# Products of the identity ahead of six waits of TensorE, in a decoder layer on eight cores

### What does this kernel compute?

```python
def layer(x, c, conv_prev, g_mix, w_ada, b_ada, w_in, g_v, w_s, b_s, w_conv, w_out, g_ffn, w_ff1, w_ff2):
    mod = jax.nn.silu(c) @ w_ada + b_ada                           # (B, 6*D), D = 1024
    sh1, sc1, gt1, sh2, sc2, gt2 = [m[:, None, :] for m in jnp.split(mod, N_MOD, axis=-1)]
    h = rmsnorm(x, g_mix) * (1.0 + sc1) + sh1
    u, v, bg, cg, hin = jnp.split(h @ w_in, [512, 1024, 1536, 2048], axis=-1)
    u = jax.nn.gelu(u)
    v = rmsnorm(jax.nn.gelu(v).reshape(bsz, t, 8, 64), g_v.reshape(8, 64))
    a_out = u * chunk_spatial_mix(v, w_s, b_s).reshape(bsz, t, 512)   # causal, in chunks of 128
    y_conv, new_conv = short_conv(cg * hin, conv_prev, w_conv)        # depthwise, width 3
    b_out = bg * y_conv
    x = x + gt1 * (jnp.concatenate([a_out, b_out], axis=-1) @ w_out)
    h2 = rmsnorm(x, g_ffn) * (1.0 + sc2) + sh2
    x = x + gt2 * (jnp.square(jax.nn.relu(h2 @ w_ff1)) @ w_ff2)       # D_FF = 4096
    return x, v.reshape(bsz, t, 512), new_conv
# applied to x_prompt (8, 2048, 1024) and x_sample (128, 1, 1024), then a final rmsnorm
```

### What was edited?

TensorE gets a helper that waits until the last reader of a bank is done and then multiplies the f32 identity by itself n times into the first 128 columns of that bank. No engine reads these products, and no semaphore is raised by them. It is called at six places: five times with bank 7, once with bank 1.

```diff
+        def busy(n, bank=7):
+            ps, before = psum[bank], banks.emptied[bank]
+            pe.wait_ge(*before)
+            for _ in range(n):
+                eng.matmul(ps[:, 0:128], lhsT=identf, rhs=identf, start=True, stop=True)
+
...
         spread_cols("gv")
+        busy(8)
         ada_cols(2)
+        busy(6)
         first_transposes(0, 0)
         u_part(0, 0)
         first_transposes(0, 1)
+        busy(4, 1)
         ada_cols(3)
         first_transposes(1, 0)
         u_part(0, 1)
...
         spatial(1, 0)
         spatial(1, 1)
+        busy(8)
         bias_cols("B")
         for c in range(4):
             b(0, c)
         banks.ring, banks.i = [0, 1, 2, 3, 4, 5, 6], 0
+        busy(8)
         sample_setup()
         ch(1, 0)
...
         for i in range(NT):
             for f in range(32):
+                if (i, f) == (0, 0):
+                    busy(5)
                 ff1(i, f)
```

### What does the profiler show before the change?

One profiled execution on the slowest core, in us unless ns is written; L12 is line 12 of the kernel. 1 busy time (PEld: TensorE's weight loads), 2 busy tenths in 40 slices (PEclk: granted clock), 3 DMA queues, 4 the chain that ended last, 5 costly groups with the idle time before them and its releaser, 6 DMA issues.

```text
span 766.8 us, 15960 instructions; the slowest of 8 cores (761.7 to 766.8 us)
## 1 busy us (share of the span) xinstructions
PE 722.4 (94%) x5775; PEld 497.7 (65%) x5775; DVE 369.9 (48%) x799; ACT 271.7 (35%) x573; POOL 151.6 (20%) x161
## 2 busy tenths in 40 slices
PE   2788879999999998999999999999999999999996
PEld 1655567757576775854884774874864865855854
DVE  0322767776757656541644434533543533534523
ACT  3535525333334332531450450440540531521511
POOL 4222711645363352210020000000000000000000
PEclk9898789999999999999999999999999999999999
DMA  9999997967989739960301201201201211201001
GB/s 154 209 184 156 229 172 98 176 141 181 158 171 149 156 57 159 180 105 0 110 4 55 86 3 55 84 1 56 83 1 56 83 9 48 83 16 41 29 1 56
DMA packets 55010, 72.76 MB, mean 95 GB/s; under 512 B 14468, under 2 KB 42886, under 8 KB 54934
## 3 DMA queue, kind: packets, MB, share of 16 engines
q0 software_dynamic: 32320, 36.70, 34.0%
q1 hardware_dynamic: 22614, 35.04, 14.5%
HBM read 90.46 MB, written 14.86 MB: 137 GB/s over the span
## 4 chain that ended last, share of the span: by engine, by line
PE 90%; DMA 3%; DVE 2%; issue 2%; ACT 2%; POOL 1%; DVEq 0%; POOLq 0%; ACTq 0%
PE ps L726 29%; PE ps L734 25%; PE ps L444 13%; PE ps L571 7%; PE ps L758 4%; DMA ada<-w_ada 3%; PE ps L495 2%; PE ps L463 1%; PE ps L382 1%; PE ps L475 1%; PE ps L671 1%; PE ps L415 1%; PE ps L404 1%; PE ps L556 1%; DVE acc L1170 1%
## 5 line engine op out<-in xcount | busy, mean ns | idle before, releaser
L726 PE MATMUL ps<-hT,wff 128*128 128x256 bf16 (+1 forms) x2048 | 230.2, 275 | 3.0 <-DVE tmpy L1167 1.7
L726 PEld LDWEIGHTS ps<-hT,wff 128*128 128x128 bf16 x2048 | 200.5, 98 | 31.7 <-issue 3.8
L734 PE MATMUL ps<-wff,f1T 128*128 128x512 bf16 (+1 forms) x928 | 194.6, 372 | 0.0
L1797 POOL TENSOR_TENSOR stat<-stat,mhalf 128x1 f32<-128x1 f32 (+1 forms) x64 | 57.2, 896 | 538.9 <-DVE stat L1173 538.7
L1031 ACT ACTIVATE rr<-ps,bF 128x256 f32<-128x256 f32 x256 | 117.4, 472 | 111.6 <-PE ps L726 65.6
L734 PEld LDWEIGHTS ps<-wff,f1T 128*128 128x128 bf16 x928 | 90.8, 98 | 101.4
L1167 DVE TENSOR_TENSOR f1T<-rr 128x256 bf16<-128x256 f32 x256 | 106.6, 425 | 77.9 <-ACT rr L1031 77.2
L1167 DVE TENSOR_TENSOR tmpy<-ps,gt1B 128x512 f32<-128x512 f32 (+1 forms) x33 | 22.3, 675 | 129.2 <-PE ps L734 109.4
L1042 ACT ACTIVATE tmpA<-X 128x1024 f32<-128x1024 f32 x14 | 14.8, 1057 | 153.8 <-DVE X L1167 153.8
L1826 POOL TENSOR_TENSOR X<-tmpx,X 128x512 f32<-128x512 f32 x32 | 41.9, 1320 | 23.7 <-DVE tmpx L1167 23.7
L1170 DVE SCALAR_TENSOR_TENSOR hb<-X,stat,g1B 128x1024 bf16<-128x1024 f32 x28 | 37.4, 1352 | 1.6 <-POOL stat L1797 1.6
(11 more groups left out here) (205 smaller groups left out, 668.7 us busy)
## 6 DMA issues: line engine op xcount, KB each, us to landing
wff<-w_ff POOLq DMA_DIRECT2D x16, 1024.0 KB, 19.7
ada<-w_ada POOLq DMA_DIRECT2D x12, 1024.0 KB, 19.4
X<-x_p SPq DMA_DIRECT2D x16, 512.0 KB, 9.7
y_p<-X SPq DMA_DIRECT2D x14, 512.0 KB, 2.9
x_scr<-X SPq DMA_DIRECT2D x12, 512.0 KB, 5.8
X<-x_scr SPq DMA_DIRECT2D x12, 512.0 KB, 3.9
wout<-w_out POOLq DMA_DIRECT2D x2, 1024.0 KB, 15.3
win_u<-w_in POOLq DMA_DIRECT2D x2, 512.0 KB, 21.6
```

Source lines behind the costliest of these rows:

```text
L726: ins = eng.matmul(ps[:, 0:w], lhsT=wff1[p][:, k, o:o + 128], rhs=h[:, k, 0:w], start=(k == 0), stop=(k == 7))
L734: ins = eng.matmul(ps[:, 0:w], lhsT=f1T[:, k, rows(j)], rhs=wff2[:, k, lo:lo + w], start=(k == 0), stop=(k == 31))
L1797: return eng.tensor_tensor(out=out, in0=in_, in1=mhalf[:, 0:n], op=ALU.pow)
```

### How fast was the old version?

| what | value |
|---|---|
| time, median of 3 runs | 883.3 us |
| lowest and highest run | 767.81 us, 893.87 us |
| the profiled execution: its time | 768.81 us |
| its span on the slowest core (all cores) | 766.8 us (761.7 to 766.8 us) |
| mean granted clock of TensorE, by core | 0.979 to 0.988 |
| PE busy | 722.4 us, 94% of the span |
| DVE, ACT, POOL busy | 48%, 35%, 20% |
| chain that ended last | PE 90%, DMA 3%, DVE 2%, issue 2%, ACT 2% |
| granted clock by fortieths of the span, in tenths | 9 8 9 8 7 8, then 9 throughout |

### What did the forecast say?

TensorE, busy for 94% of the span, was taken as the bound. From 768.81 us, early about even, middle -1.6 and mixer -1.7 us at best were summed to -3.8 us likely: 765 us, range 757 to 895 us.

### Did it help?

About level: a run takes 0.24% less time than it did.

Over 20 runs of each kernel the changed one takes 767.51 us (median), the kernel before 769.34 us; compared run against run the ratio is 0.9976, with a 95% interval from 0.9968 to 0.9984. That is 1.8 us less (1.2 to 2.5). The 883.3 us that stood ahead of the prediction came from three runs of which two were disturbed; the comparison leaves such runs out.

The account below looks back on a forecast made before the run.

Parts of the forecast that it names:

- The middle: B columns and sample set-up wait near 100 us: clock stays up, saving 2.6 us, about 1 us cost, net -1.6 us.
- The channel mixer: Five products in the 1.28 us wait ahead of it bring its first 32 products from 5.40 to about 3.65 us: -1.7 us at best.
- The three early groups: First waits: products run late, but a raised clock may give back about 2.6 us; about even, +1 to -2 us.
- The best case of 6 us: Whole kernel: the sum of the terms at best, -6 us, against -3.8 us likely.
- The strongest case for the other side: Whole kernel: the clock does not react, the products run late at the low rate, and it takes 772 us.

### Why was the prediction wrong: right in the middle by two errors that cancel, two terms too large elsewhere?

The main cause of the measured gain is the clock behind TensorE's wait for VectorE at the sample set-up, about 100 us into the span. Before, all eight cores of the profiled execution ran their first C and h products there at a lowered clock (1.91 us for the first eight), and with the products filling the wait all eight ran at 1.04 us. From these products to the fourth tile's first v product the cores need 25.0 instead of 26.6 us on the mean. The two groups that fill this wait (ahead of the B columns and ahead of the sample set-up) alone made the kernel 0.17% faster (0.02 to 0.33%). With the five products ahead of the channel mixer added it was 0.32% faster (0.20 to 0.44%), in its interval no different from the whole change with 0.24% (0.16 to 0.32%).

The forecast was 765 us from a run of 768.81 us, a gain of 3.8 us; measured was 1.8 us (1.2 to 2.5). Its range, 757 to 895 us, held the time, but was far wider than anything the change could move. Term by term:

- **The middle, forecast -1.6 us, held in its mechanism; that the number came out too was luck.** The two groups alone gave -1.3 us (-2.5 to -0.2), and 1.6 us in their own stretch. But the forecast was a saving less a cost, and both were about 1 us too large: the saving was put at 2.6 us, read from the slowest core, where 14.3 us from the first C product to the next piece of the modulation products would have become 11.9; on the mean of eight cores 13.5 became 11.9, a saving of 1.6 us. And the cost of the products ahead of the B columns was put at 1 us; none can be seen in that stretch (from the spatial products ahead of the B columns to the set-up 9.8 us with these products and 9.8 without them), since the rows of VectorE that TensorE waits for come no later that can be measured. They are even useful: with the set-up's products alone 5 of 16 cores still lost the clock, with both groups 0 of 24.
- **The channel mixer, forecast -1.7 us, is the step that failed most.** The forecast took five products in a wait of 1.28 us to bring the next 32 products up to full clock. The row was real (5.40 us for 32 products that take 3.95 at full clock, so 1.45 us to gain there), but it was read from the one core of eight on which the clock had fallen; the other seven already took 3.95 us behind a wait as long (1.28 to 1.32 us). The forecast called the 1.7 us the best case and yet counted them in full in the likely sum. The five products alone made the kernel 0.6 us faster (1.5 faster to 0.2 slower) and moved the mean span of the cores by 0.2 us. The page shows the slowest core, and a core is slowest also because such things happened to it.
- **The three early groups (products in TensorE's waits of the first 30 us), forecast about -0.5 us (+1 to -2), gave +0.5 us (-0.5 to +1.5) alone**, and leaving them out lost nothing. The forecast granted that the clock might come up; it did, and the first u products took 1.91 instead of 3.57 us. What it missed is that the next products wait for a load, and start at about the same time whatever TensorE did ahead of them (29.5 us before, 29.7 with the early groups alone, 30.0 with all six, on the mean of the cores): the wait grew from 1.25 to 2.75 us on the profiled cores, the clock fell in it, and the second u block, which the forecast had counted on, was as slow as before (3.54 us against 3.57). The Trainium skill, "TensorE: Matmul & The Clock Gate", section "HAM oscillation — how this bites in real kernels", tells of bursts of products that start slowly each time because the engine waits for a load between them; this trace agrees, with a granted clock of 0.56 from 30.0 to 37.2 us behind that wait.

The best case of 6 us does not follow from the terms either: -2, -1.6 and -1.7 us make 5.3 us, or 6.3 with no cost ahead of the B columns.

The strongest case for the other side, that the clock does not react and the kernel takes 772 us, did not come: the clock reacted at all three places, and no group cost time that can be measured.

One thing is only in part explained. With the eight products ahead of the set-up, with or without those ahead of the B columns, and without the mixer's, 12 of 16 cores (two executions) ran slowly at the mixer's start; without any of these groups, 2 of 16. The wait there was 1.28 us on most of them either way. The Trainium skill, "TensorE: Matmul & The Clock Gate", says in Part 1 that the point at which the clock comes up varies from run to run for the same kernel; here the point at which it falls differs between the cores of one execution (5 fell and 3 held in one).

The traces' records of the granted clock tell the two kinds of core apart. On each of the 64 cores profiled the clock changed only at times that lie on an even grid, within 0.003 us. On all 14 cores on which the clock fell at the mixer, the first product there starts between 0.03 us ahead of a point of this grid and 0.38 us behind it; on the 18 cores of the same four executions on which it held, the start is 0.34 us or more ahead of the nearest point or 0.72 us or more behind it. The gain in the middle moves this start: it comes 192.4 to 194.2 us after the set-up without the middle groups and 190.9 to 191.1 us after it with both. So in these executions it went with an accident of timing whether this wait cost anything, and the middle groups shifted that timing; no run moved the start by itself, so this is not shown as the cause of the more frequent falls. The spans are too coarse to show what the falls cost on the mean: the middle's two groups gave 1.2 ± 0.2 us and the mixer's group 0.2 ± 0.2 us by themselves, and 1.7 ± 0.2 us together.

### What carries over to other kernels?

Products that nobody reads can hold TensorE's clock through a wait and cost nothing measurable here while they fit into it, but they pay only where the work behind them is bound by TensorE: ahead of a load that lands at a fixed time, the speed won is waited away. Fill the whole wait, if need be by pushing TensorE's own earlier products into it. And before a loss of a microsecond is read off the page's slowest core, look up the same row on the other seven: what stands on one core of eight is an event, what stands on all eight is a cost.

### What did the runs show of the hardware that was not expected?

Behind a wait of 1.28 us, with TensorE busy at full clock ahead of it but for one pause of 0.7 us, the granted clock fell to 1.2 GHz on some cores (from 0.98 to 0.53 on one, with 32 products in 5.45 instead of 3.95 us), while other cores of the same execution passed a wait as long at full clock. At the set-up of the kernel before the clock fell on all eight cores, with waits of 3.6 to 4.5 us, yet for different lengths: 13.2 to 14.3 us were needed for the same products, against 11.9 us on each core where it held. Much of the 5 us by which the eight cores of one execution differ goes with such falls. In the execution of before the five cores with spans of 761.7 to 763.5 us had run for 13.7 to 17.1 us at the lower clock by 750 us, the three with 765.9 to 766.8 us for 23.9 to 30.7 us.
